# Fused hybrid decoder layer on eight cores: order of loads, transposes and products changed at four seams

## The diff under test

It starts the first weight loads once input tile 1 has landed instead of tile 2; puts the second halves of the v products of tiles 0 to 2 ahead of tile 3's transposes; puts tile 4's transposes ahead of the last products of tiles 0 to 2, and so ahead of their layer norms; holds the column sums of squares for three projections instead of two; lets eight instead of six weight pages be held in the pooling and attention stages; moves the second q projection ahead of the first scores, and the second scores behind the first gate projection; loads the output weights, the read-back of block 0 and `norm_post` from a queue that runs as soon as pages are free; and at the end lets SyncE alone wait, for the output stores alone.

```diff
--- before.py
+++ after.py
@@ -446,7 +446,7 @@
     dma_sp(ident[:], ident_d, writes=[id_b], sem="d_c1")
     for i in range(1, 4):
         nt_load(i, xrows(i))
-    pump(4, waits=[xt_b[2].wtok])
+    pump(4, waits=[xt_b[1].wtok])
     dma_sp(small[:], small_d, writes=[small_b], sem="d_c0")
     P.op("dve", lambda e: e.memset(one_row, 1.0), writes=[stat_b])
     P.op("dve", lambda e: e.memset(stat[:, 0:384], 0.0), writes=[stat_b])
@@ -532,10 +532,10 @@
     v_mm(1, 0, 0, 0)
     x_pe(2)
     v_mm(2, 0, 0, 0)
+    for tt in range(3):
+        v_mm(tt, 0, 0, 1)
     x_pe(3)
-    v_mm(3, 0, 0, 0)
-    for tt in range(4):
-        v_mm(tt, 0, 0, 1)
+    v_mm(3, 0, 0)
     x_a(4)
     for part in range(2):
         for tt in range(4):
@@ -543,12 +543,13 @@
     drop(*VN, dyn=False)
     take(*VN)
     vn_b += [nbuf("vn%d" % tt, VN[tt // 4]) for tt in range(NTT)]
-    for kh, part in ((0, 0), (0, 1), (1, 0), (1, 1)):
+    for kh, part in ((0, 0), (0, 1), (1, 0)):
         for tt in range(3):
             v_mm(tt, 1, kh, part)
-            if (kh, part) == (1, 1):
-                v_ln(tt)
     x_pe(4, (7, 7))
+    for tt in range(3):
+        v_mm(tt, 1, 1, 1)
+        v_ln(tt)
     x_a(5)
     v_mm(3, 1, 0)
     v_mm(3, 1, 1)
@@ -677,7 +678,7 @@
                                                             rhs=oss[:, 0:1], start=False, stop=True,
                                                             skip_group_check=True))
             P.group("pe", fns, reads=[accl_b], writes=[ssb])
-        pend.append((ss_group, rr["pj"] + 2))
+        pend.append((ss_group, rr["pj"] + 3))
 
     def silu_of(b):
         i = rr["c"] % 3
@@ -895,7 +896,7 @@
                         drop(memn_p)
             if tb == 3:
                 wdone(("xa", g), ("ga", g))
-            pump(keep=0, cap=6)
+            pump(keep=0, cap=8)
     assert kvn == 8
 
     def wo_load(db):
@@ -1023,11 +1024,10 @@
     a_second(*a_pend.pop())
     c_setup()
     c_1a_copy(0)
+    c_1a(1)
     c_1b(0)
-    c_1a(1)
     c_1a_copy(1)
-    c_1b(1)
-    pump(keep=0, cap=6)
+    pump(keep=0, cap=8)
 
     rbr_b = [Buf("rbr%d" % tb) for tb in range(4)]
 
@@ -1103,13 +1103,20 @@
         orow.pop(tt)
         xres.pop(tt)
 
+    def gp_load():
+        gp["p"] = dyn()
+        gp["b"] = nbuf("gpost", gp["p"])
+        dma_sp(page_f(gp["p"]), norm_post_d.partition_broadcast(128), writes=[gp["b"]], sem="d_g")
+
+    out_q = [(3, 0, lambda: wo_load(0)), (3, 0, lambda: wo_load(1)), (3, 0, lambda: wo_load(2)),
+             (3, 13, lambda: y_load(0)), (2, 0, gp_load)]
+
     for n in range(len(blocks)):
         hh, tb = blocks[n]
         c_2(n)
+        if n == 0:
+            c_1b(1)
         if n + 1 == len(blocks):
-            gp["p"] = dyn()
-            gp["b"] = nbuf("gpost", gp["p"])
-            dma_sp(page_f(gp["p"]), norm_post_d.partition_broadcast(128), writes=[gp["b"]], sem="d_g")
             flush_ss()
             take_orow(0)
             wo_unit(0, 0)
@@ -1123,19 +1130,14 @@
             wdone(("q", hh))
         if tb == 3:
             wdone(("gc", hh))
-        if hh < 3:
-            pump(keep=0, cap=6)
-        if n == 11:
-            for db in range(1):
-                wo_load(db)
         if hh == 3:
             drop(*HT[tb])
             if tb == 1:
                 branch_rstd(0)
-                y_load(0)
-                wo_load(1)
-            if tb == 2:
-                wo_load(2)
+        pump(keep=0, cap=8)
+        while out_q and snext["i"] == len(stream) and len(free) >= out_q[0][0] and n >= out_q[0][1]:
+            out_q.pop(0)[2]()
+    assert not out_q
     drop(kv_p, ring_p, acc_p, A0, A0 + 1, PS0, PS1)
     wo_load(3)
     load_xres(0)
@@ -1171,7 +1173,7 @@
         if tt % 4 == 3:
             for br in range(3):
                 drop(ypage.pop((tt // 4, br))[0])
-    P.barrier()
+    P.lists["sp"].append((None, sorted((s, v) for s, v in P.count.items() if s.startswith("d_o")), None))
 
     sem_names = sorted(P.count.keys())
     sems = {n: es.enter_context(nc.semaphore(n)) for n in sem_names}
```

## What the kernel has to compute

```python
h    = rmsnorm(x, norm_pre)                         # x: (4, 4096, 2048)
proj = h @ w_in                                     # 7168 columns
xa, ga, u, vb, gb, q, gc = split_cols(proj, IN_SPLITS)      # 1024 each
k_m, v_m = split_cols(rmsnorm(mem, mem_norm) @ w_kv, ...)   # 256 memory tokens
ya = pool_mixer(xa, pool_w, pool_scale) * silu(ga)          # trailing means over 2/4/8/16, minus the token
yb = spatial_gating(u, vb, ln_g, ln_b, sgu_w, sgu_b) * silu(gb)  # chunks of 128 tokens
yc = memory_cross_attention(q, k_m, v_m) * silu(gc)         # 4 heads of 256
y  = concat(rmsnorm(ya, g_a), rmsnorm(yb, g_b), rmsnorm(yc, g_c))  # 3072
x  = x + rmsnorm(y @ w_out, norm_post)
```

## Where the time went without the edit

| what | value |
|---|---|
| profiled execution | 1316.7 us; span of its slowest core 1315.2 us |
| spans of the cores | 1305.9 to 1315.2 us |
| granted TensorE clock, by core | 0.973 to 0.978 |
| TensorE busy | 1226.3 us, 93% of the span |
| VectorE, ScalarE, GpSimd busy | 37%, 36%, 16% |
| shares of the chain that ended last | TensorE 87%, DMA 4%, SyncE's queue 2% |
| waits of TensorE: for y_scr, for weight pages | 34.8 us (once), 8.3 us (twice) |

### Its profile

How to read it: one execution, slowest core, us unless ns; L and a number is a source line. 1 busy time by engine, 2 the same in 40 slices (tenths; PEclk the granted TensorE clock), 3 DMA queues, 4 the chain that set the end, 5 groups by cost and what they waited for, 6 DMA issues and landing times.

```text
span 1315.2 us, 17992 instructions; the slowest of 8 cores (1305.9 to 1315.2 us)
## 1 busy us (share of the span) xinstructions
PE 1226.3 (93%) x6208; PEld 583.2 (44%) x6208; DVE 486.6 (37%) x776; ACT 474.0 (36%) x876; POOL 215.3 (16%) x205
## 2 busy tenths in 40 slices
PE   5799999999999999999979999999269999999995
PEld 2345444444444455454534444444124444444442
DVE  4257633332322333444422333333012454443433
ACT  4367633422222222221234555555222222222221
POOL 1000001211211112120110011112122222222221
PEclk9999999999999999998989999999679999999998
DMA  8945323651414243535431331117987291432311
GB/s 189 244 150 162 70 77 72 118 102 38 84 33 77 52 77 74 103 67 104 81 80 33 64 66 38 35 33 131 166 246 186 84 330 67 187 126 103 127 67 65
DMA packets 53052, 138.37 MB, mean 105 GB/s; under 512 B 24897, under 2 KB 37313, under 8 KB 39249
## 3 DMA queue, kind: packets, MB, share of 16 engines
q0 software_dynamic: 7632, 50.86, 22.7%
q1 hardware_dynamic: 45330, 86.36, 20.4%
HBM read 153.39 MB, written 29.36 MB: 139 GB/s over the span
## 4 chain that ended last, share of the span: by engine, by line
PE 87%; DMA 4%; SPq 2%; DVE 2%; ACT 2%; issue 1%; POOL 1%; DVEq 0%; ACTq 0%; POOLq 0%
PE ps L278 86%; SPq L290 2%; DMA mem_pages<-norm_post 2%; DMA mem_pages<-w_pages 1%; DMA mem_pages<-x 1%; PE ps L281 1%; DVE mem_pages L856 1%; ACT mem_pages L983 0%; POOL mem_pages L666 0%; DVE mem_pages L824 0%; ACT mem_pages L509 0%; ACT mem_pages L507 0%; ACT mem_pages L408 0%; ACT L983 0%; POOL accl L666 0%
## 5 line engine op out<-in xcount | busy, mean ns | idle before, releaser
L278 PE MATMUL ps<-mem_pages 128*128 128x512 bf16 (+2 forms) x5760 | 1201.0, 371 | 51.8 <-DMA mem_pages<-y_scr 34.8
L278 PEld LDWEIGHTS ps<-mem_pages 128*128 128x128 bf16 x5760 | 557.3, 98 | 681.6 <-issue 75.2
L666 POOL TENSOR_TENSOR mem_pages<-mem_pages 128x512 f32<-128x512 f32 x72 | 91.1, 1266 | 634.7 <-ACT mem_pages L659 632.4
L653 ACT ACTIVATE mem_pages<-mem_pages,small_c 128x512 bf16<-128x512 f32 x96 | 68.8, 716 | 284.3 <-DVE mem_pages L725 148.6
L1070 DVE SCALAR_TENSOR_TENSOR mem_pages<-ps,stat,mem_pages 128x512 f32<-128x512 f32 x128 | 96.1, 751 | 203.1 <-PE ps L278 182.4
L1078 POOL TENSOR_TENSOR mem_pages<-mem_pages 128x512 f32<-128x512 f32 x64 | 80.9, 1265 | 286.7 <-ACT jk L1075 243.5
L1075 ACT ACTIVATE jk<-mem_pages 128x512 bf16<-128x512 f32 x64 | 40.3, 629 | 219.6 <-DVE mem_pages L1070 219.6
L856 DVE TENSOR_TENSOR mem_pages<-mem_pages 128x526 f32<-128x526 f32 (+3 forms) x80 | 56.0, 700 | 101.5 <-ACT mem_pages L850 96.5
L715 DVE TENSOR_TENSOR mem_pages<-ps,mem_pages 128x512 f32<-128x512 f32 x32 | 22.1, 691 | 141.4 <-PE ps L278 141.4
L701 DVE CAST mem_pages<-ps 128x512 bf16<-128x512 f32 (+1 forms) x24 | 14.4, 602 | 137.7 <-PE ps L278 129.7
L685 ACT ACTIVATE mem_pages<-ps 128x512 f32<-128x512 f32 x96 | 54.6, 591 | 26.4 <-PE ps L278 24.4
(11 more groups left out here) (57 smaller groups left out, 413.0 us busy)
## 6 DMA issues: line engine op xcount, KB each, us to landing
mem_pages<-w_pages POOLq DMA_DIRECT2D x44, 1024.0 KB, 11.2
mem_pages<-x SPq DMA_DIRECT2D x32, 1024.0 KB, 7.4
out<-mem_pages SPq DMA_DIRECT2D x15, 1024.0 KB, 4.8
y_scr<-mem_pages SPq DMA_DIRECT2D x96, 128.0 KB, 2.3
mem_pages<-y_scr SPq DMA_DIRECT2D x12, 1024.0 KB, 19.0
mem_pages<-w_pages POOLq DMA_DIRECT2D x8, 512.0 KB, 17.8
mem_pages<-mem SPq DMA_DIRECT2D x2, 1024.0 KB, 5.4
mem_pages<-mem_norm SPq DMA_DIRECT2D x1, 1024.0 KB
```

The lines of the kernel that those rows point to most:

```text
L278: return lambda e: e.matmul(out, lhsT=lhsT, rhs=rhs, start=start, stop=stop)
L653: P.op("act", lambda e: e.activation(out=yv, in_=tmp, func=AF.Copy, scale=gbr[:, c:c + 1]), reads=[tmp_b[i], gbr_b], writes=[ring_b[r]])
L666: P.op("pool", lambda e: e.tensor_tensor(out=accl_v if last else acc, in0=acc, in1=dst, op=ALU.add), reads=[dst_b, acc_b[tb]], writes=[acc ...
```

## On the chip

Run time went down by 4.3%.

The changed kernel took 1261.53 us (median) against 1317.2 for the kernel before: ratio 0.9566, 95% interval 0.9545 to 0.9587. Some executions of several kernels here are slower, with a lower granted clock on one die or both; ratios and intervals leave them out (of the last experiment's 13 executions two remain), medians do not.

The account below looks back on a forecast made before the run. TensorE was taken to set the time nearly everywhere, so closing its gaps counts: 25 + 1 + 5 + 2.5 + 3 + 5.5 + 0.5, some 43 us saved, predicting 1274 us, between 1262 and 1287.

Parts of the forecast that it names:

- 25 us of gain: End of attention: read-back data expected near 938 instead of 964, some 25 us saved of the 35 us wait.
- 1 on the clock behind the wait: End of attention: the long idle left the clock low, costing about 1.6 us, of which 1 was counted.
- The way to a slower kernel that the forecast named: Attention: streaming weights delay DMA transposes, three waits of 14.4 us, seam gains nothing, about 1325 us; slower by over 0.5%: 0.02.
- The end without the barrier is worth 1 us at most: Kernel end: dropping the barrier gains 1 us at most; 0.5 entered in the sum.
- a wait was priced at its own length: Pooling's weight wait of 3.2 us should vanish, counted 3; the seam's GpSimd wait of 3.3 gets covered by projections.
- about 5 us stay saved: Tile 4's second transposes: of 8.4 us waiting for ScalarE, about 5 stay saved, since its backlog then meets tile 5.
- Start and tile 4: Kernel start: 5 us from tile 4's transposes plus 2.5 from earlier weight loads, counted as 2 to 3.
- The seam of pooling and attention: Waits for GpSimd (3.3) and query copies (3.6) get projections to cover them; 5 to 6 us counted, 5.5 summed.
- the forecast's 43 us: Whole kernel: sum of all gains, 25 + 1 + 5 + 2.5 + 3 + 5.5 + 0.5, some 43 us.

Follow-up runs that it names:

- the last experiment: Tile 4's transposes alone moved ahead of the last products of tiles 0 to 2, against the kernel before: 1318.47 and 1319.81 us, ratio 1.0002.

## Afterwards

### Why the prediction was right in the mechanism and too low in the sum

**The main cause: the read-back of block 0 no longer shares its transfers with output weights.** The read-back is three pages of branch results, which the first output products need; in the kernel before, TensorE waited 34.8 us for them. The forecast put 25 us of gain on this, and 1 on the clock behind the wait. It measured 27.7 us on core 6, the slowest of the kernel before. With only the queue of loads changed (output weights loaded as pages come free, ahead of the read-back), the ratio was 0.9759 (some 32 us, 27 to 36); with the same queue, but six of the weight pages moved behind the read-back in the program, it was 0.9995. So about half of the 56 us is the place of six pages of weights relative to three pages of read-back. Each SDMA engine takes turns between the queue rows that it has work for, says the Trainium skill (page "DMA: Bandwidth & Descriptors", section "Queues, rings and completion order"); the traces agree in effect: issued on SyncE's queue with GpSimd's weight pages in flight, the read-back held TensorE 31.3 to 36.4 us by core, without them 0 to 1.3. The last softmax's DMA transpose was late beside it: issued at 922.31 in the kernel before, it landed after 39.6 us, which the wait for the read-back hid.

The forecast had the data land about 9 us after TensorE asked for it. The read-back did take 8.4 to 14.4 us on core 6, as the later ones do; but TensorE asked for it later, because a DMA transpose of attention came late (core 6 of the changed kernel: its issue behind three weight pages, then what TensorE waited for, and at the end the landing times of all 16 transposes):

```profile
880.29 1.64 POOL L293 DMA_DIRECT2D mem_pages<-w_pages  x3
...
884.70 1.64 SPq L993 DMA_TRANSPOSE mem_pages<-mem_pages  x1
...
905.25 6.40 PE L278 MATMUL ps<-mem_pages 128*128 128x512 bf16 x19 [5.68 <-DMA mem_pages<-mem_pages]
...
920.01 7.93 PE L278 MATMUL ps<-mem_pages 128*128 128x512 bf16 x35 [1.25 <-DMA mem_pages<-y_scr]
...
DMA to landing us min/median/max: 3.0/3.1/20.6
```

This transpose, of the last attention block but one, landed after 20.4 us. TensorE waited 5.7 us for it (3.4 to 6.7 by core), and then only 1.3 for the read-back. Behind the 5.7 us the clock stood at 0.50 for some 4 us and cost about 1.9 us, as much as it had cost behind the old wait (1.6): the 27.7 us are waits, and the 1 us booked on the clock didn't come. The way to a slower kernel that the forecast named (transposes delayed by streaming weights, in three batches) thus did occur, and three times: the transposes issued 4.3 to 4.4 us behind a batch of three weight pages, at 710.58, 805.76 and 884.70 us, took 20.4 to 20.6 us. It was priced at 43 us and cost one wait of 5.7: TensorE never waited for the first two. In the program they have more products between issue and use; at the last block but one no projection of a later block is left to fill the time. That this is why is read from the program, not tested.

**First failed step: "The end without the barrier is worth 1 us at most".** From the start of the last VectorE work to the end of the span, core 6 took 13.0 us before and 5.9 after. Before, each of five engines waits at the end for every semaphore. With the end alone changed (SyncE alone waits, for the output stores) the stretch took 5.5, and the kernel 0.9956 of its time. With the barrier kept, but the output stores' semaphores last in each engine's list, 9.9. So the barrier cost 7.5 us, 3.1 of them in semaphore waits that stood behind the output stores' in alphabetical order; the last store's data had moved by about 1307 us, and the span ended at 1315.2. What the other 4.4 us consist of is not separated: they went when the other four engines no longer waited, and SyncE only for the stores. The forecast gave no reason for its 1 us; the tail of 8 us without a transfer stands in the trace of the kernel before.

**Second failed step: a wait was priced at its own length.** Pooling's wait for a weight page (3.2 us) and the wait for GpSimd at the seam of pooling and attention (3.3) were booked at face value. Behind each, the granted clock on the slowest core stood at 0.50 (1.2 of 2.4 GHz) for 5 to 6 us, and the products in them took twice as long, some 3 us more. With only these two waits removed (the column sums held for one projection more, eight weight pages held in pooling) the kernel ran at 0.9918 (9 to 13 us), and the clock at these two places was 1.00. The Trainium skill (page "TensorE: Matmul & The Clock Gate", section "What's actually happening") has half rate as the clock's resting state, which activity lifts; the trace agrees, with 0.50 behind an idle stretch and 1.00 after some busy time. The forecast knew this for the wait of 35 us, where it counted 1 us, and did not carry it to the short ones. But 3 us is the price on the slowest core, and it is not certain for any one wait. Behind the weight wait the same 164 products took 28.73 us on two cores of the kernel before, 30.0 to 31.6 on the other six. Behind GpSimd's wait, 3.3 us on every core, the same 36 products took 7.93 us on two cores, 9.62 on five and 10.84 on the slowest; and behind the next wait, 3.6 us, the slowest core's clock was 1.00. What decides between cores, the runs don't show.

**Third failed step: "about 5 us stay saved" at tile 4.** In the kernel before, TensorE waited 8.4 us in the transposes of input tile 4 for ScalarE, busy with three layer norms; the change puts these transposes first. With this alone, the ratio was 1.0002 (0.998 to 1.0024). ScalarE still has the three layer norms and tile 5's squares to do; tile 5's normalised rows now come behind them, so TensorE waits 6.1 us before tile 5's transposes, plus 3.4 us for tile 4's own rows and copy. The forecast saw this backlog and priced it at 3 us; ScalarE's chain, not the order on TensorE, was the limit. In the changed kernel the 6.1 us are there too. Start and tile 4 were booked at 7.5 us together and gave 4.9. Of these, 3.3 are there at the first product of the v projection (21.63 against 24.92 us on core 6), where the earlier weight loads act; the rest lies between it and tile 6's transposes. The earlier loads and the order of tile 3 were not run alone.

**The seam of pooling and attention** was forecast at 5.5 and gave 10.1 us: of the difference some 3 us are the clock behind GpSimd's wait. The other waits there (3.6 us for the query copies, 1.1 for the second) fell to 0.96 and 0.2 on core 6; that it was the reordered scores rests on the two traces, as no run had this part alone.

So the forecast's 43 us became 56 on core 6 by the end (+6.6), the seam (+4.6), pooling (+3.3) and the end of attention (+1.7), less the start (-2.6). By their ratios the parts run alone give 31.8 + 5.8 + 10.8 + 0, or 48.4 of the 57.2 us that the ratio of the whole makes; the remaining 9 should be the start and the reordered scores, to which the traces give 4.9 and 3.5.

### What to carry to other kernels

A transfer that the main engine waits for should be issued when no bulk load is in flight on any queue: bulk loads that are needed later belong ahead of it as soon as buffers are free. Price a stall of TensorE as its length plus what the clock column shows in the slices behind it; busy time hides that part, and it differs from core to core (0 to 3 us here), so it is to be read on the slowest one. Compare the last transfer with the end of the span: what lies between can be a barrier's list of waits, as here, and can be cut down to the outputs.

### What was not expected of the hardware

- Behind stalls of only 3.2 and 3.3 us the slowest core's granted clock stood at 0.50 for 5 to 6 us of busy time; behind one of 3.6 us on the same core it stayed at 1.00.
- Issued 4.3 to 4.4 us behind three weight pages, a DMA transpose within SBUF took 20.4 to 20.6 us to land instead of 3.1, three times in sixteen.
- A closing barrier of five engines added 7.5 us behind the last output store, and reordering its waits recovered 3.1.
